# Router logits computed with the router's weights as the stationary operand, in two column tiles

**Profile.** How to read it: one execution, slowest core, us unless ns; L and a number is a source line. 1 busy time by engine, 2 the same in 40 slices (tenths; PEclk the granted TensorE clock), 3 DMA queues, 4 the chain that set the end, 5 groups by cost and what they waited for, 6 DMA issues and landing times. The chain is left out here.

```text
span 2345.3 us, 24486 instructions
## 1 busy us (share of the span) xinstructions
PE 2021.0 (86%) x8692; PEld 1109.8 (47%) x8692; DVE 1055.1 (45%) x1702; ACT 869.1 (37%) x1423; POOL 229.3 (10%) x232
## 2 busy tenths in 40 slices
PE   3999989989869999999994999967887787777776
PEld 1444455554646667677673444434545322222222
DVE  0532256662379999999994114045424110011101
ACT  2211145551247888888884225112121100000000
POOL 2000010000001232232221000010000000000000
PEclk8999999999779999999997999988997899999999
DMA  9233302531448999999976111000026699999997
GB/s 324 59 108 136 133 1 73 164 127 70 179 184 335 377 368 388 372 371 386 376 274 221 62 36 36 0 0 0 0 108 271 280 399 405 408 407 410 406 412 294
DMA packets 79504, 525.15 MB, mean 224 GB/s; under 512 B 7025, under 2 KB 8080, under 8 KB 54864
## 3 DMA queue, kind: packets, MB, share of 16 engines
q1 hardware_dynamic: 66976, 486.55, 52.9%
q0 software_dynamic: 10960, 36.86, 5.8%
q10 hardware_dynamic: 1504, 0.86, 0.1%
HBM read 503.28 MB, written 20.99 MB: 224 GB/s over the span
## 5 line engine op out<-in xcount | busy, mean ns | idle before, releaser
L1230 DVE TENSOR_TENSOR WSPLIT<-RING,WSPLIT 128x1024 fp32r<-128x1024 f32 x384 | 448.5, 1218 | 36.8 <-ACT WSPLIT L1636 35.6
L1636 ACT ACTIVATE WSPLIT<-RING 128x1024 fp32r<-128x1024 f32 x384 | 399.0, 1061 | 97.6 <-PE PS L677 87.9
L677 PE MATMUL PS<-WSPLIT,XSPLIT 128*96 128x512 f32 x1536 | 367.9, 397 | 7.6 <-issue 4.4
L727 PE MATMUL PS<-RING,XR 128*64 128x512 f32 x1024 | 254.6, 650 | 78.3 <-DMA RING<-in_moe_w_up 39.2
L677 PEld LDWEIGHTS PS<-WSPLIT,XSPLIT 128*96 128x96 f32 x1536 | 246.8, 163 | 116.1 <-DVE WSPLIT L1230 9.7
L814 PE MATMUL PS<-RING,UT 128*128 128x512 f32 (+1 forms) x480 | 191.2, 552 | 3.7 <-issue 1.9
L727 PEld LDWEIGHTS PS<-RING,XR 128*64 128x64 f32 x1024 | 74.5, 148 | 247.2 <-issue 132.9
L677 PE MATMUL PS<-WSPLIT,HSPLIT 128*96 128x512 f32 x768 | 185.1, 397 | 4.4 <-DVE WSPLIT L1230 4.3
L1283 DVE TENSOR_TENSOR XR<-XR,PS 128x512 f32<-128x512 f32 x16 | 11.0, 688 | 319.6 <-PE PS L727 319.6
L677 PEld LDWEIGHTS PS<-WSPLIT,HSPLIT 128*96 128x96 f32 x768 | 123.7, 163 | 62.9 <-DVE WSPLIT L1230 7.0
L990 PE MATMUL PS<-RING,UT 128*128 128x512 f32 x320 | 140.2, 596 | 1.3 <-issue 0.8
(11 more groups left out here) (238 smaller groups left out, 2313.6 us busy)
## 6 DMA issues: line engine op xcount, KB each, us to landing
RING<-in_moe_w_gate SPq DMA_DIRECT2D x64, 2048.0 KB, 12.6
RING<-in_moe_w_up SPq DMA_DIRECT2D x64, 2048.0 KB, 13.4
RING<-in_moe_w_down SPq DMA_DIRECT2D x64, 2048.0 KB, 10.5
RING<-in_ada_w SPq DMA_DIRECT2D x24, 2048.0 KB, 10.1
RING<-in_gla_w_in SPq DMA_DIRECT2D x6, 2048.0 KB, 8.4
RING<-in_attn_w_in SPq DMA_DIRECT2D x4, 2048.0 KB, 13.9
xhat<-XR POOLq DMA_DIRECT2D x10, 512.0 KB, 17.2
RING<-in_gla_w_out SPq DMA_DIRECT2D x2, 2048.0 KB, 9.9
```

Source lines behind the costliest of these rows:

```text
L677: last = mm(bank(out + nn)[0:NPAD, :], X[:, x_part, kk, :], w[:, w_part, nn * BW:(nn + 1) * BW], start=(kk == 0 and x_part + w_part == 0), ...
L727: last = mm(o.rearrange("p (x k) -> p x k", k=4), X, w.rearrange("p (x k) -> p x k", k=KD)[:, :, 4 * nn:4 * nn + 4], start=(kk == 0), stop ...
L1230: v.tensor_tensor(w[:, 1], RING[:, sl, k * D:(k + 1) * D], w[:, 0].bitcast(F32), ALU.subtract).then_inc(slot_free[sl] if k == 3 else s.low, 1)
L1636: a(WSPLIT[:, buffer_of(e, i), 0], RING[:, sl, k * D:(k + 1) * D], ACT.Copy).then_inc(s.high, 1)
```

**Timings so far.**

| What | us |
|---|---|
| median of three runs | 2347.96 |
| profiled execution's own time | 2347.09 |
| span of the profile | 2345.3 |
| TensorE busy | 2021.0 |
| VectorE busy | 1055.1 |
| ScalarE busy | 869.1 |
| GpSimd busy | 229.3 |

**Reference program.**

```python
def expert_choice_ffn(hh, w_router, w_gate, w_up, w_down):
    b, n, d = hh.shape                       # n = 512 or 256, d = 1024
    cap = EC_CAPACITY * n // N_EXPERTS       # 64 or 32 tokens for each of 16 experts
    aff = jax.nn.softmax((hh @ w_router).astype(jnp.float32), axis=-1)
    gate, idx = lax.top_k(aff.transpose(0, 2, 1), cap)
    xg = jax.vmap(lambda hb, ib: hb[ib])(hh, idx)
    ...

u = rms_norm(h, norm2_g[layer]) * (1 + m[4]) + m[3]
h = h + m[5] * expert_choice_ffn(u, moe_router[layer], ...)
```

**Change tried.** The router's weights of a layer are padded with zeros from 16 to 32 columns into `RWP` by GpSimd, ahead of the stage. They become the stationary operand, and 128 tokens of `UT` stream past. Even k go to output partitions 0 to 31 and odd k to 32 to 63, two column tiles of the array, so that each holds a partial sum with experts on partitions and tokens along the row. ScalarE copies 48 of these rows to `LROW`, and a product with a constant 48x16 selection matrix adds the two halves and turns them back to tokens on partitions, in the bank where the logits stood before. The logits of a tile use banks 5 and 6 in turn, and the turning back of tile t-2 stands behind the logits of tile t-1.

```diff
+C_SEL = C_WIN + 64
+C_ALL = C_SEL + E
+    out[:, C_SEL:C_SEL + E] = np.arange(P)[:, None] % 32 == np.arange(E)[None, :]
...
+        LROW = xr(8320, 2, P)
+        RWP = xr(8640, KD, ADA_W)          # ADA_W is 32, KD is 8, P is 128, E is 16
...
                 def logits(t):
                     pe.wait_ge(s.evac_act, s.n.evac_act + t + 1)
                     pe.wait_ge(s.evac_dve, s.n.evac_dve + t + 1)
+                    r = rt[l]
+                    if t >= 2:
+                        pe.wait_ge(r.part_out, r.n.part_out + t - 1)
                     for k in range(KD):
-                        last = mm(bank(4)[:, t * E:(t + 1) * E], UT[:, k, t * P:(t + 1) * P], RW[:, l, k, :],
-                                  start=(k == 0), stop=(k == KD - 1))
+                        half = (k % 2) * ADA_W
+                        last = mm(bank(5 + t % 2)[half:half + ADA_W, 0:P], RWP[:, k, :], UT[:, k, t * P:(t + 1) * P],
+                                  start=(k < 2), stop=(k >= KD - 2))
+                    last.then_inc(r.part, 1)
+
+                def regroup(t):
+                    r = rt[l]
+                    pe.wait_ge(r.part_out, r.n.part_out + t + 1)
+                    last = mm(bank(4)[:, t * E:(t + 1) * E], LROW[0:48, t % 2, :], CONST[0:48, C_SEL:C_SEL + E],
+                              start=True, stop=True)
                     if t == tiles - 1:
-                        last.then_inc(rt[l].logits, 1)
+                        last.then_inc(r.logits, 1)
...
                     if w and t:
                         logits(t - 1)
+                    if w and t >= 2:
+                        regroup(t - 2)
                 if w:
                     logits(tiles - 1)
+                    regroup(tiles - 2)
+                    regroup(tiles - 1)
...
             def norm(l, w, tiles):             # ScalarE
                 ...
                     last.then_inc(s.evac_act, 1)
+                    if w and u:
+                        evac_part(l, u - 1)
+                if w:
+                    evac_part(l, tiles - 1)
+
+            def evac_part(l, t):
+                r = rt[l]
+                act.wait_ge(r.part, r.n.part + t + 1)
+                a(LROW[0:48, t % 2, :], bank(5 + t % 2)[0:48, 0:P], ACT.Copy).then_inc(r.part_out, 1)
...
             begin(pool, "pool", 4)
+            pool_after(g.memset(RWP, 0.0))
+            pool_after(g.tensor_copy(RWP[:, :, 0:E], RW[:, 0]))
             end(pool, "pool")
...
                 begin(pool, "pool", n)
+                if n == 12:
+                    pool_after(g.memset(RWP, 0.0))
+                    pool_after(g.tensor_copy(RWP[:, :, 0:E], RW[:, 1]))
```

More of the change, by code:

```diff
@@ L61 @@
 C_WIN = C_FLIP + P
-C_ALL = C_WIN + 64
+C_SEL = C_WIN + 64
+C_ALL = C_SEL + E
 BSPAN = (ROWS - 1) * DC + 32
@@ L268, in build @@
         routing = ("logits", "shifted", "exps", "aff", "turned", "packed", "routed", "gate_turned", "gate_act")
-        rt = uses(group("route", *routing), [dict.fromkeys(routing, 1)] * 2)
+        rt = uses(group("route", "part", "part_out", *routing),
+                  [dict(part=t, part_out=t, **dict.fromkeys(routing, 1)) for t in (TT, LT)])
         once = ("silu", "hidden", "h_turned", "routes", "idx_next", "ht_high", "ht_low", "weighed")
```

**Outcome.** Change in run time: -0.86%.

The changed kernel took 2329.57 us (median of 4 runs, 2326.78 to 2330.41) against 2347.2 us for the kernel before (4 runs, one more than stood above; 2344.37 to 2348.74): ratio 0.9914, 95% interval 0.9900 to 0.9929. That is 17.6 us less by the medians. The forecast was 2339 us with a range of 2334 to 2346 us; the kernel was faster than the whole range.

A forecast was written before the change was run, and what follows sets the result against it. TensorE was taken to bound the kernel in both routing stages. Savings of some 5.9 us in layer 0 and 4 in layer 1, less one for table load and handovers, gave 9 us: 2339 us, range 2334 to 2346.

The forecast's parts named there:

- TensorE bounds both stages, and that the time gained there reaches the end of the kernel: Both routing stages: TensorE never pauses in layer 0's; savings of 5.9 us there and 4 in layer 1 move later work forward.
- the slack that was argued: Before layer 1's experts: DMA share 0.12, so the weight stream has slack and the start simply moves forward.
- The price of a tile's logits: Router products, both layers: 0.9 us a tile, 1.8 at 1.2 GHz if loads stay hidden, against 3.43 before.
- That the clock would stay where it was: Both stages: four of layer 0's tiles priced at 1.8 us, layer 1's four at 7.2 together, the 1.2 GHz level.
- The turning back and the last round: Added per stage: turnings back 2.6 us in layer 0, 1.7 in layer 1; final round through ScalarE about 0.8 each.
- The exposed table load: ScalarE's table load, taken together with handovers: one microsecond off the gain.
- The column tiles work at the same time: Logit products: two column tiles assumed concurrent; if one after the other, or loads unhidden, 3.5 us a tile, kernel 2354 us.

**Why the forecast had the direction and missed the size.**

- **The main cause.** The change keeps TensorE at 2.4 GHz in two stages in which the kernel before fell to 1.2 GHz. Before, the granted clock was 0.50 from about 625 us to the end of layer 0's logits and throughout layer 1's; after, it was 1.00 from 621 us on, and from soon after 1773 us in layer 1. The kernel before with nothing altered but the router products' streams, 128 columns (the same 16 eight times over) in place of 16, kept the clock at 1.00 and took 2331.3 us against 2348.5, a ratio of 0.9933 (0.9916 to 0.9949). That is 17.1 us from more work; the whole change gave 17.6. By the profiled stages the long streams alone took 24.1 to 14.9 us in layer 0 and 17.2 to 10.0 in layer 1, 16.4 of the 19.7 us that the change took off there; the other 3.3 us came with the narrow loads and the two column tiles, the turning back paid.
- **That TensorE bounds both stages, and that the time gained there reaches the end of the kernel: right.** The two stages lost 11.2 and 8.5 us, 19.7 of the 20.7 us between the profiled spans. Behind them nothing gave it back: 1138.8 us from layer 0's reduction to layer 1's first logit product in both traces, and the weight stream, which ran at a DMA share of 0.12 just ahead of layer 1's experts, had the slack that was argued.
- **The price of a tile's logits: near at the high level, not seen whole at the low one.** Forecast were 0.9 us at 2.4 GHz and 1.8 at 1.2, a quarter of the time of 16 products with the same load width and 512 columns. Measured were 1.07 us in all tiles of layer 0, a sixth of a microsecond more, and 1.66 us in layer 1's first tile, which began at the low level and ended at the high one.
- **That the clock would stay where it was: wrong, and this is the step that failed.** The forecast priced four of layer 0's six tiles and all four of layer 1's at 1.2 GHz, because the stage had that clock before. It took the granted clock for a property of the stage, when it followed from the very products that the change replaces. Seven of these eight tiles took 1.07 us where 1.8 stood, some 0.7 us each, 5 us together. It also left the turnings as they were: a tile's eight went from 1.95 to 1.16 us, in five tiles, another 4 us. The two make 9 of the 11.7 us by which the profiled spans (20.7 us apart) passed the 9 us forecast. The direction was thus right for a reason that carried the smaller part: the forecast gain was to come from the narrow loads and the two column tiles at an unchanged clock, and against long streams at the high clock these gave 3.3 us.
- **The turning back and the last round: both priced too dear.** 0.43 us each was forecast for turning a tile's logits back, at the low level; the stage ran at the high one, and the next instruction followed 0.32 us after it began (623.59 to 623.91 us), which is still more than half of 0.43. For the last round through ScalarE 0.8 us was forecast, beside the last turning back; the two together took 0.87 us, from the end of the last logits (631.50 + 1.07) to the reduction.
- **The exposed table load: there, and small.** The forecast took a microsecond off its gain for this load and for handovers. ScalarE's load of the exponential's table (1.28 us) used to be over long before the logits were. It now starts behind the last copy of partial sums, and the exponential starts at 634.19 us, 0.20 us after VectorE's subtraction ended (633.73 + 0.26), against 0.03 us before (645.74 and 645.45 + 0.26). Layer 1 shows the same, 0.2 us. The whole microsecond was too much.
- **The column tiles work at the same time, as supposed.** With both halves in one tile a tile's logits took 1.93 us in place of 1.07, and the kernel 2336.0 us in place of 2329.6. The Trainium skill's page "TensorEngine Tiling (Array Packing)", section "When to Use Tiling", recommends this exchange of operands with column tiling where the streamed side is 64 columns or fewer. The trace agrees for the pair, with a stage of 12.9 us in layer 0 against 14.9 with long streams alone, while the exchange with one tile (17.8 us) lost against them.
- **What kept the clock up.** That wide loads, the DMA traffic or the turnings alone pull it down is excluded: all were there in the run with long streams alone. A pause didn't pull it down in the kernel before either: TensorE was busy without one from 617.49 us to the fall at about 625 us. Beyond that the form of the rule stays open. Cutting the changed kernel's products into streams of 16 columns, eight times as many, made it take 2370 us, and its clock fell to 0.50 behind a pause of 2.20 us but was up again in the last tile. Nor do long streams hold it in every case: in the changed kernel, right behind layer 0's stage, it was 0.50 from 637 to 640 us while products with loads of 128 and streams of 128 columns kept TensorE busy, after TensorE had paused for 2.26 us (633.33 to 635.58 us). The Trainium skill's page "TensorE: Matmul & The Clock Gate", section "What's actually happening", says that a monitor sets the clock by how busy the engine has been. The trace bears this out only if busy is not read off the profile's busy column: the kernel before showed TensorE busy for 4.00 of 4.00 us from 625 to 629 us, at 0.50.

**What to carry to other kernels.**

A stage where TensorE is always busy and the granted clock still reads 0.50 should be asked what its products stream: here, wide loads followed by 16-column streams, and lengthening the streams to 128 columns, even with copies, took 17.1 us off the kernel in two edited statements. A forecast for a change that alters the form of TensorE's products has to price the stage at both levels of the clock, neighbouring transposes included, and give both cases a chance. Exchanging the operands costs a copy and a turning back, and paid here against the long streams only with two column tiles at once (stage of 12.9 us against 14.9); in whole-kernel time the two can't be told apart (2329.6 and 2331.3 us).

**What the runs showed of the hardware.**

- The profile's busy time of TensorE doesn't tell whether the clock will be granted. With loads and products overlapping and no pause, it was busy 4.00 of 4.00 us at 0.50 with streams of 16 columns, and 4.00 of 4.00 at 1.00 with streams of 128.
- Near the same clock the longer stream cost nearly nothing: 16 load and product pairs of float32 took 2.07 us with 16 columns at the start of layer 0's stage, where the clock of the stretch was 0.93, and 1.95 us with 128 columns at 1.00. The wide load bounded the first, as 124 pairs with loads of 32 and the same 16 columns took 2.14 us; it hid beside the stream in the second, as loads of 32 with 128 columns took 1.93 us.
- A product of 16 columns with a load of 32, in two column tiles, came every 0.031 us at the low level (128 in 3.99 us), and every 0.017 us at the higher (124 in 2.14 us).
- A sequence of 128 such pairs per tile brought pauses of 2.20 us and more in TensorE that no wait explains; whether they come from the fetching of instructions was not tried.
- Turnings alone let the clock rise once: in the changed kernel it went from 0.50 to 1.00 between 619.5 and 620.5 us, when TensorE had done nothing but turn tiles since 616.96 us. The same turnings in layer 1 ended at 0.50.
